# Projection units cut into one to four parts by a cost model, set-up modulation one chunk ahead, and evacuations beside local attention moved to ScalarE

### Which function is being tuned?

```python
u = x * (1.0 + scale[:, None]) + shift[:, None]
proj = u @ w_in
qa, ka, va, ga, qb, kb, vb, gb = jnp.split(proj, SPLIT_OFFSETS, axis=-1)
oa = window_gqa(qa, ka, va, sink, rel_bias) * jax.nn.silu(ga)      # local: 8 heads of 64, 128 keys each side
ob = diff_attention(qb, kb, vb, lq1, lk1, lq2, lk2, subln_w, rel_bias, lambda_init) * jax.nn.silu(gb)
h = jnp.concatenate([oa, ob], axis=-1) @ w_out
return layer_norm(ALPHA * x + gate[:, None] * h, ln_g, ln_b)
...
# diff_attention, 4 heads, two maps of head width 64 each, all keys:
logits = jnp.einsum('bqhmd,bkhmd->bhmqk', qb, kh).astype(jnp.float32) * (HEAD_DIM ** -0.5)
p = jax.nn.softmax(logits + bias[None, :, None], axis=-1)
w = p[:, :, 0] - lam * p[:, :, 1]
return jnp.einsum('bhqk,bkhe->bqhe', w.astype(vh.dtype), vh)
```

### What does the change do?

Five things. A matmul unit is now given as a range (lo, hi) of eighths and may be split over 1, 2, 3 or 4 steps, whatever a recursive search with a model of a step's duration picks; a step gets a part of at most one unit. In the set-up, ScalarE and VectorE modulate chunk c + 1 before they evacuate keys and values of chunk c. The local keys and values of chunk 0 move from tile 0 to tile 3 of the first head, the keys and values of the second head's chunk 0 from tile 7 to tile 0, and units KA, VA, QA that share a tile with local steps are held until step 8. In a step that holds a unit of transposes (X, OT, WT), the filler goes in front of the products. Evacuations of K, Q, QA (and V of the prompt) that fall into a local step are done by ScalarE in place of VectorE.

```diff
@@ -159,14 +160,16 @@
             if p == 0 and h < 3:
                 T = 8 * h + t
                 if last:
-                    units += kv(0, h + 1, 0) + qg(0, h + 1, 0)
+                    units += (kv(0, h + 1, 0) if h else []) + qg(0, h + 1, 0)
                 else:
                     units += visit((0, t + 1), Unit('Q', p=0, h=h, c=t + 1), Unit('G', p=0, h=h, c=t + 1),
                                    Unit('K', p=0, h=h + 1, c=t + 1), Unit('V', p=0, h=h + 1, c=t + 1))
                 if T > 0 and not (T % 3 == 1 and T > 3):
                     units += turn(xchunk.pop(0))
-                if T % 3 == 0:
-                    units += kva(0, T // 3)
+                if T == 0:
+                    units += kv(0, 1, 0)
+                elif T % 3 == 0:
+                    units += (kva(0, 0) if T == 3 else []) + kva(0, T // 3)
                 elif T % 3 == 1:
                     if T > 3:
                         local = (0, T // 3 - 1)
@@ -214,12 +217,17 @@
                         if t == 3:
                             units += kva(1, 4, 1, 16)
                         units += ga(1, t)
+                        for u in units[-4:]:
+                            u.late = 12 if t > 0 else 0
                     for c in cs:
                         units += kv(1, h + 1, c)
                 elif t > 0:
                     units += row(1, 4, 14)
             if local is not None:
                 ot.late = 17
+                for u in units:
+                    if u.kind in ('KA', 'VA', 'QA'):
+                        u.late = 8
             segs.append((ph, p, h, t, local, units))
     tail = [Unit('OT', parts=1, p=1, h=3, c=3)] + row(1, 4)
     return segs, tail
...
@@ -246,40 +254,65 @@
             steps.append(Step('main', ph=ph, p=p, h=h, t=t, g=g, gi=gi, first=g == 0, last=g == npair - 1, near=near))
         n = len(steps) - s0
         filler += [[] for _ in range(n)]
-        spread(units, s0, n, filler)
+        spread(units, steps[s0:], s0, filler)
     P.n = len(steps)
     filler += [[] for _ in range(TAIL)]
     for k, u in enumerate(tail):
-        filler[P.n + 9 + 2 * k] = [(u, part) for part in range(u.parts)]
+        filler[P.n + 9 + 2 * k] = [(u, 0, 8)]
     for k, pieces in enumerate(filler):
-        for u, part in pieces:
-            if part == 0:
+        for u, lo, hi in pieces:
+            if lo == 0:
                 u.idx = len(P.units)
                 P.units.append(u)
-            if part == u.parts - 1:
+            if hi == 8:
                 u.done = k
     return P
 
 
-def spread(units, s0, n, filler):
+SMALL = {'X': 0.46, 'OT': 0.23, 'WT': 0.23}
+SPLIT = {1: (0, 8), 2: (0, 4, 8), 3: (0, 3, 6, 8), 4: (0, 2, 4, 6, 8)}
+def spread(units, steps, s0, filler):
+    n = len(steps)
     late = sorted([u for u in units if u.late], key=lambda u: u.late)
-    queue = [(u, k) for u in units if u.late == 0 for k in range(u.parts)]
-    pace = sum(u.parts for u in units) / (n - 1.0)
-    credit = 0.0
-    for s in range(n):
-        credit += pace
-        if late and s >= late[0].late and (not queue or (queue[0][1] == 0 and queue[0][0].late == 0)):
-            u = late.pop(0)
-            queue[0:0] = [(u, k) for k in range(u.parts)]
-        while queue and credit >= 0.999:
-            here = filler[s0 + s]
-            if here and here[-1][0] is not queue[0][0]:
-                break
-            here.append(queue.pop(0))
-            credit -= 1.0
-    assert not queue and not late, (len(queue), len(late), n)
+    early = [u for u in units if not u.late]
+    def cost(s, work):
+        st = steps[s]
+        base, least = (1.0, 2.25) if st.kind == 'loc' else (1.55, 2.6 if st.first else 2.15)
+        return max(base + work, least) + 0.1 * work * work
+    @lru_cache(maxsize=None)
+    def best(i, j, s):
+        if s == n:
+            return (0.0, None) if i == len(early) and j == len(late) else (1e9, None)
+        found = (cost(s, 0.0) + best(i, j, s + 1)[0], (None, 1))
+        which = 1 if j < len(late) and s >= late[j].late else 0
+        u = late[j] if which else early[i] if i < len(early) else None
+        if u is not None:
+            for k in ((1,) if u.kind in SMALL else SPLIT):
+                if s + k > n:
+                    continue
+                total = sum(cost(s + a, SMALL.get(u.kind, 0.2175 * (SPLIT[k][a + 1] - SPLIT[k][a]))) for a in range(k))
+                total += best(i + (which == 0), j + which, s + k)[0]
+                if total < found[0] + 1e-9:
+                    found = (total, (which, k))
+        return found
+    i = j = s = 0
+    while s < n:
+        which, k = best(i, j, s)[1]
+        if which is not None:
+            u = late[j] if which else early[i]
+            for a in range(k):
+                filler[s0 + s + a].append((u, SPLIT[k][a], SPLIT[k][a + 1]))
+            i, j = i + (which == 0), j + which
+        s += k
+    assert i == len(early) and j == len(late)
 
 
 def make_tables(P):
...
@@ -432,6 +465,10 @@
             u.tile = u.c if u.p == 0 else 8 + u.c
     for k, (a, b) in enumerate(T.rows):
         assert a.tile == b.tile and a.q == b.q
+    for u in P.units:
+        k = u.done + 1
+        u.by_act = (k < N and P.steps[k].kind == 'loc' and u.kind in ('K', 'Q', 'QA')) or \
+                   (k < N and P.steps[k].kind == 'loc' and u.kind == 'V' and u.p == 0)
     T.tiles = []
     for k, (a, b) in enumerate(T.rows):
         if not T.tiles or T.tiles[-1].tile != a.tile:
...
@@ -694,9 +731,10 @@
                                 start=(dc == 0), stop=(dc == 7))
             return ins
 
-        def v_matmuls(pe, out, ur, blks):
-            for i in blks:
-                for dc in range(8):
+        def v_matmuls(pe, out, ur, eighths):
+            for k in eighths:
+                i = k // 2
+                for dc in range(4 * (k % 2), 4 * (k % 2) + 4):
                     ins = pe.matmul(out=out[:, i * 128:(i + 1) * 128], lhsT=ur[:, dc * 512 + i * 128:dc * 512 + (i + 1) * 128],
                                     rhs=Wkv[:, dc * 256 + 128:dc * 256 + 256],
                                     start=(i == 0 and dc == 0), stop=(dc == 7), skip_group_check=True)
...
@@ -786,12 +824,18 @@
                 act.copy(out=mrow[:, 1024:2048], in_=psA[0:2, 1024:2048]).then_inc(S['mra'], 1)
                 act.wait_ge(S['modd'], 1)
                 act.wait_ge(S['pset'], 3)
-                for c in range(8):
+                def modulate(c):
                     act.wait_ge(S['tr'], 2 * c + 2)
                     for dc in range(4, 8):
                         ins = act.activation(out=chunk(c, dc), in_=psA_b[:, dc * 512:(dc + 1) * 512],
                                              func=AF.Identity, bias=shf[:, dc:dc + 1], scale=s1p[:, dc:dc + 1])
                     ins.then_inc(S['ua'], 1)
+                modulate(0)
+                for c in range(8):
+                    if c < 7:
+                        modulate(c + 1)
                     act.wait_ge(S['vp'], c + 1)
                     act.copy(out=dap(VA, c * 4 * 130, [[RING * 130, 128], [130, 4], [1, 128]]),
                              in_=dap(psB, 512, [[1536, 128], [128, 4], [1, 128]])).then_inc(S['vd'], 1)
...
@@ -1192,16 +1240,16 @@
                     st = steps[n]
                     if n + 1 < N:
                         logits(n + 1)
-                    ahead = st.first or st.last or st.kind == 'loc'
+                    ahead = st.first or st.last or st.kind == 'loc' or any(u.kind in SMALL for u, lo, hi in filler[n])
                     if not ahead:
                         products(n)
-                    for u, part in filler[n]:
-                        piece(u, part)
+                    for u, lo, hi in filler[n]:
+                        piece(u, lo, hi)
                     if ahead:
                         products(n)
                 else:
-                    for u, part in filler[n]:
-                        piece(u, part)
...
@@ -1228,6 +1276,19 @@
                         act.activation(out=PT[n % 2][:, 1024:2048], in_=psA[:, 1024:2048], func=AF.Exp, bias=bias).then_inc(S['xb'], 1)
                 if n > 0:
                     for u in T.done_at[n - 1]:
+                        if u.by_act:
+                            W.wait_ge('fl', u.idx + 1)
+                            W.wait_ge('fe', u.idx)
+                            W.wait_ge('pv', u.pv)
+                            if u.kind == 'K':
+                                act.copy(out=KT[:, u.pos * 128:u.pos * 128 + 512], in_=psC[:]).then_inc(S['fe'], 1)
+                            elif u.kind == 'V':
+                                act.copy(out=dap(VA, u.pos * 130, [[RING * 130, 128], [130, 4], [1, 128]]),
+                                         in_=dap(psC, 0, [[512, 128], [128, 4], [1, 128]])).then_inc(S['fe'], 1)
+                            elif u.kind == 'Q':
```

(25 more changed lines are left out.)

### Where does the old version spend its time?

The page is one execution under the profiler, slowest core; times in us unless marked ns, Lnnn a source line. Parts: engine busy times, 40 slices in busy tenths (PEclk is TensorE's granted clock), DMA queues, the critical chain, the costliest instruction groups (busy, mean ns, idle before and its releaser), DMA issues.

```text
span 3075.3 us, 77349 instructions; the slowest of 8 cores (3038.8 to 3075.3 us)
## 1 busy us (share of the span) xinstructions
PE 2788.3 (91%) x30327; PEld 1772.4 (58%) x30672; DVE 1263.4 (41%) x2443; ACT 2235.6 (73%) x2408; POOL 288.7 (9%) x336
## 2 busy tenths in 40 slices
PE   6789998999899999989999999999999999889994
PEld 1546556565566565556665666665665665565552
DVE  0223435444445445453445444255222443253444
ACT  1366677777777787768777778777877777868882
POOL 3010001000010000120011110011000000020001
PEclk9778899999999999999999999999999999999997
DMA  9573324223352413333344333444432122142222
GB/s 232 126 152 100 85 69 104 61 53 87 79 113 68 114 50 68 108 100 110 113 137 139 113 125 100 142 134 123 129 115 60 70 84 85 60 154 71 72 78 84
DMA packets 119800, 312.71 MB, mean 102 GB/s; under 512 B 42772, under 2 KB 68756, under 8 KB 97944
## 3 DMA queue, kind: packets, MB, share of 16 engines
q1 hardware_dynamic: 69656, 268.93, 25.5%
q0 software_dynamic: 49792, 38.81, 9.9%
HBM read 283.58 MB, written 62.92 MB: 113 GB/s over the span
## 4 chain that ended last, share of the span: by engine, by line
PE 72%; ACT 10%; issue 9%; DVE 5%; DMA 4%; POOL 0%; SPq 0%; ACTq 0%; DVEq 0%; POOLq 0%
PE ps_psB L1113 27%; PE ps_psA L1076 16%; PE ps_psC L1147 9%; PE ps_psC L1156 6%; ACT sb_PT L1228 6%; PE ps_psC L1184 5%; PE ps_psC L700 5%; ACT sb_PT L1226 2%; DMA sb_XC<-xp 1%; DVE sb_PT L1341 1%; DMA sb_WX<-w_in 1%; DMA utp<-sb_WA 1%; PE ps_psC L1165 1%; DVE sb_OA L1380 1%; DMA sb_WA<-w_ada 1%
## 5 line engine op out<-in xcount | busy, mean ns | idle before, releaser
L1226 ACT ACTIVATE sb_PT<-ps_psA 128x1024 bf16<-128x1024 f32 x832 | 852.2, 1024 | 430.3 <-PE ps_psA L1076 427.1
L1113 PEld LDWEIGHTS ps_psB<-sb_VA,sb_PT 128*128 128x128 bf16 x16384 | 948.5, 98 | 324.9 <-issue 317.3
L1113 PE MATMUL ps_psB<-sb_VA,sb_PT 128*128 128x129 bf16 x16384 | 1124.9, 222 | 4.1 <-DVE sb_OAg L1365 2.1
L1228 ACT ACTIVATE sb_PT<-ps_psA 128x1024 bf16<-128x1024 f32 x832 | 849.4, 1021 | 0.0
L1076 PE MATMUL ps_psA<-sb_QT,sb_KT 64*128 64x512 bf16 x4096 | 678.5, 387 | 92.1 <-ACT sb_PT L1228 76.6
L1076 PEld LDWEIGHTS ps_psA<-sb_QT,sb_KT 64*128 64x128 bf16 x4096 | 195.7, 93 | 471.5 <-issue 413.3
L1156 PE MATMUL ps_psC<-sb_UR,sb_WX 128*128 128x512 bf16 x791 | 205.2, 384 | 25.8 <-DMA sb_WX<-w_in 7.6
L1184 PE MATMUL ps_psC<-sb_WX,sb_OTL 128*128 128x512 bf16 x694 | 181.3, 384 | 23.4 <-DMA sb_OTL<-ot 9.8
L1147 PE MATMUL ps_psC<-sb_UR,sb_Wqg 128*128 128x512 bf16 x660 | 178.8, 389 | 19.5 <-DVE sb_QT L1280 9.8
L700 PE MATMUL ps_psC<-sb_Wkv,sb_UR 128*128 128x128 bf16 x2816 | 183.9, 221 | 8.6 <-DVE sb_KT L1268 8.6
L1226 ACT ACTIVATE sb_PT<-ps_psA,sb_cdiff 128x1024 bf16<-128x1024 f32 x128 | 142.6, 1114 | 61.9 <-PE ps_psA L1076 61.8
(11 more groups left out here) (132 smaller groups left out, 2208.4 us busy)
## 6 DMA issues: line engine op xcount, KB each, us to landing
sb_UR<-uts SPq DMA_DIRECT2D x89, 1024.0 KB, 6.2
sb_UR<-utp SPq DMA_DIRECT2D x46, 1024.0 KB, 5.0
sb_XBF<-xs POOLq DMA_DIRECT2D x16, 1024.0 KB, 13.1
uts<-sb_UR SPq DMA_DIRECT2D x16, 1024.0 KB, 7.9
sb_ZA<-xp SPq DMA_DIRECT2D x32, 512.0 KB, 7.4
yp<-sb_ZA SPq DMA_DIRECT2D x32, 512.0 KB, 2.8
sb_WA<-w_ada SPq DMA_DIRECT2D x8, 1536.0 KB, 15.8
ot<-sb_OS SPq DMA_DIRECT2D x96, 128.0 KB, 1.7
```

The source lines that it names most:

```text
L1113: ins = pe.matmul(out=psB[:, o:o + 129], lhsT=PT[n % 2][:, c0:c0 + 128], rhs=VA[:, pos * 130:pos * 130 + 129], start=(st.first and x == 0 ...
L1226: act.activation(out=PT[n % 2][:, 0:1024], in_=psA[:, 0:1024], func=AF.Exp, bias=bias).then_inc(S['xa'], 1)
L1228: act.activation(out=PT[n % 2][:, 1024:2048], in_=psA[:, 1024:2048], func=AF.Exp, bias=bias).then_inc(S['xb'], 1)
```

### What were the times without the change?

| | |
|---|---|
| time, median of 3 (lowest, highest) | 3053.0 us (3050.24, 3118.79) |
| the profiled execution | 3077.66 us, slowest core's span 3075.3 us |
| spans of the cores in it | 3038.8 to 3075.3 us; clock of cores 0-3 0.967, of 4-7 0.984 |
| TensorE busy | 2788.3 us, 91% |
| ScalarE busy | 2235.6 us, 73% |
| VectorE busy | 1263.4 us, 41% |
| main steps, local steps | 1024, 96 |
| one exponential 128x1024 (line 1226) | 1024 ns, x832; two in a main step |

### What did the forecast say?

TensorE, busy 91% of the span, was taken to bound the kernel, so only its idle time could be won. Terms of 35 + 16 + 8 + 15 = 74 us took 3053 to about 2979 us, 8 times in 10 between 2940 and 3025.

### What happened to the run time?

New time over old: 0.9846, so faster.

| | before | after |
|---|---|---|
| median time of four runs (lowest to highest) | 3051.62 us (3047.71 to 3118.79) | 3003.78 us (3000.66 to 3005.53) |
| ratio | | 0.9846, 95% interval 0.9827 to 0.9866 |
| spans of cores 4 to 7, profiled execution | 3038.8 to 3051.7 us | 2986.9 to 3003.9 us |
| TensorE busy, core 5 | 2776.6 us, 91% | 2779.5 us, 93% |
| start of the first exponential, mean of cores 4 to 7 | 148.4 us | 123.6 us |

The changed kernel is 1.5% faster: 47 us of 3050. One of the four runs before (3118.79 us), and cores 0 to 3 in the profiled execution before (granted clock 0.967 against 0.984 on cores 4 to 7), were in a slower state that every kernel falls into at times, so the ratio leaves that run out and the set-up is compared on cores 4 to 7.

The account below looks back on a forecast made before the run.

Parts of the forecast that it names:

- The search: Main steps: better-fitting filler wins about 35 us of TensorE's 76.6 us of waits for the second exponential.
- Set-up: Set-up chunks: modulating a chunk ahead removes TensorE's 2.3 us of waits in about seven of eight chunks, 16 us.
- transfers are idle in the set-up: Set-up: the reason given why the 16 us can be won, as transfers are idle then and do not bind.
- Local keys out of tile 0: Tile 0: moving the local keys out removes the 7.6 us wait for their weights, booked as 8 us.
- VectorE relieved beside local steps: Local steps: VectorE is late and ScalarE has room for evacuations; perhaps 15 us go.
- the 19.0 us of waits for VectorE's multiplication: Local steps: waits for VectorE's multiplication alone, cited as evidence that VectorE is late; part of the 15 us term's basis.
- Thirds of a unit: Main steps: half a unit overshoots ScalarE, no filler leaves TensorE idle; a third (0.65 us) would just fill the step.
- the 144: Units of transposes (64 X, 32 OT, 48 WT): too short to fill a step, keeping perhaps 35 to 40 us of waits.
- The strongest way to the other side: Evenly filled steps: TensorE and ScalarE wait in turn, 0.1 us in 1,000 steps eats 100 us, about 3080 us.
- two small terms: Set-up modulation a chunk ahead, 16 us, and local keys out of tile 0, 8 us.

### Why was the prediction right in sign and range, and where its sum was off?

The forecast was 2979 us with a range of 2940 to 3025 us; the kernel took 3003.8 us. It is faster, but by 47 us and not by 74 us.

The main cause of the gain is not the new way of cutting units. Three small parts give it: with the set-up reordered, the local keys moved and evacuations beside local steps put on ScalarE, and the units still dealt in halves at an even pace, the kernel took 2998.6 us, ratio 0.9842; the whole change took 3003.8 us, ratio 0.9846. The search and the new place of the transposes cancel: one gave 13 us, the other cost 15 us.

- **Set-up, forecast 16 us, measured 23 us** (done alone: ratio 0.9924). The mechanism was right: TensorE waited about 2.4 us in each chunk for the modulation, which stood behind evacuations that wait for TensorE in turn. The size was low for two reasons. In the mean of cores 4 to 7 these waits came to 19.5 us before and were gone with the reordering alone. And the granted clock rose from 0.86 to 0.93 of 2.4 GHz in the mean of the set-up, where the same matmuls kept TensorE busy for 49.9 us in place of 58.6 us. This agrees with the Trainium skill, TensorE: Matmul & The Clock Gate, section on the HAM clock gate, by which the slower clock is the default and activity of the array releases it. Of the 27 us by which the set-up got shorter, 4 us came back as longer waits for transfers behind it. The forecast's reason that transfers are idle in the set-up holds for its middle only: on core 0 their share of the DMA engines' time was 0.01 from 110 to 130 us, and 0.86 or more up to 100 us. It did no harm: TensorE waited 5.2 us for x there after the change and 6.0 us before (core 4).
- **Local keys out of tile 0, forecast 8 us, measured 14 us** (ratio 0.9924 to 0.9878 when added to the set-up). The term was taken from a core that waited 7.6 us for the weights and had its first exponential late, at 156.7 us. Another core of the same execution, with its first exponential at 147.6 us, waited 14.0 us, and 16.3 us with the faster set-up. The 14 us hold the other moves of units made with it, which no run took apart. Waits for transfers fell by 14 us (25.7 to 11.3 us); the search later brought 9 us of such waits back.
- **VectorE relieved beside local steps, forecast 15 us, measured 11 us** (ratio 0.9878 to 0.9842). TensorE's projection units waited 18 us less for VectorE. But the 19.0 us of waits for VectorE's multiplication, which the forecast named first, stayed: the products' waits for VectorE were 23.2 us without this part and 23.9 us with it. The Trainium skill, TensorEngine Tiling (Array Packing), section PSUM Bottleneck, advises to use both ScalarE and VectorE for evacuation; the 18 us agree with it.
- **The search, forecast 35 us, measured 13 us** (ratio 0.9842 to 0.9798 with products first). Here the step failed. The waits for the exponentials fell even more than forecast, from 96.9 to 48.7 us in the mean of the cores, but a wait that is gone at one place was taken for time won. The units' and transposes' waits for VectorE at the single bank psC rose by 27 us, those for transfers by 9 us and TensorE's busy time by 6 us, while the products' waits fell by 7 us. The 27 us stand in the last steps of the groups (from 0 to 20.2 us) and in the first (from 1.2 to 8.3 us). There the filler is issued in front of the products, and the search filled all 48 last steps, which the even pace had left empty: so a unit meets the bank before the one ahead of it is evacuated. About 18 of the 27 us are waits behind units of gates, whose bank ScalarE's tanh and then VectorE have to read. A rule that kept the first steps empty moved these waits into the last steps and made the kernel 37 us slower, as that filler also hides VectorE's copy of the accumulators (the products' waits for VectorE rose from 17.0 to 50.3 us). No run put the filler of a last step behind its products.
- **Thirds of a unit, on which the search's term rests, were mostly not to be had.** There are 1120 steps, and about 160 of them go to units of transposes (the forecast counted 144; by the matmuls in the trace there are 48 units of transposed outputs of the global heads and not 32; by its own prices the 144 keep 41.6 us of the waits, and not 35 to 40, which is what leaves its 35 us of 76.6). That leaves about 960 steps for 482 matmul units, two for each. In the plan of the changed kernel 277 of them are halved as before, 73 are in three parts, 11 in four, and 121 stand whole in one step. What changed most is the number of steps without filler, from 137 to 23.
- **Transposes in front of the products, forecast nothing, measured a loss of 15 us** (ratio 0.9846 against 0.9798 with that order alone undone; 16 us in the pair with halves). The sum had no term for it. VectorE evacuates a unit in the next step, which takes it 0.99 us for a unit of x. With products first, TensorE works 1.08 us on them and that time passes hidden; with the transposes first, TensorE stands before the full bank, 1.04 us long behind a unit of x and up to 1.3 us behind a gate, and the products queue behind it. The transposes' waits for VectorE went from 19.6 to 51.0 us; the waits for exponentials fell by 11 us in return, so only part of it is lost.

The strongest way to the other side, TensorE and ScalarE waiting for each other in finely filled steps, did not come: waits for exponentials fell and did not rise. The brake was the single bank, which another engine has to empty.

The terms that were forecast came to 61 us where 74 were expected, and the missing term took 15 of them: 46 us, against 47 measured for the whole. That the time still fell well inside the range is in part luck: two small terms were sized too low by 13 us together, which hid part of what was lost. Each of the ratios has an interval of about 0.002 to 0.004 (6 to 13 us) on either side. By the intervals alone only the set-up and the order are clear; for the other three parts the waits and the mean spans of the eight cores say the same (3022.9, 3004.1, 2990.2 and 2976.7 us as the three are added in turn; the second of these comes from another chip).

### What carries over to other kernels?

When filler shares one accumulator bank that another engine empties, its place in the step matters as much as its length: put the independent long work (here 1.08 us of products) between a unit's end and the next unit's start, and count evacuation latency in the model that places units. Look for this in the odd steps too: here the last and first steps of a group had an order of their own, and the new filler in them took 27 us of waits. Do not book a shorter wait on one engine as time won before looking at who is waited for next. In a set-up pipeline, let the evacuating engines do the work that feeds TensorE before the work that waits for TensorE.

### What did the runs show of the hardware?

The clock. In the set-up before, core 4 was granted by turns 0.50 (1.2 GHz; from 102.5 to 105.8 us and from 119.6 to 122.9 us) and 1.00 (2.4 GHz; from 105.9 to 119.5 us and from 123.0 to 129.7 us), while TensorE waited 0.97 and 1.49 us in each chunk. After the reordering it was granted 1.00 without a break from 76 to 123 us, with TensorE 89% busy. In the mean of the set-up that is 0.85 (60 to 150 us) before and 0.94 (60 to 125 us) after. With waits of 0.97 and 1.49 us in every chunk the clock fell back again and again; with these waits closed it stayed at its upper level.

A bank that another engine empties. A unit of gates is read by ScalarE's tanh (0.60 us) and then by VectorE (0.69 us). With a whole such unit in the step before, TensorE waited 1.15 us for the bank, from the end of the next logits on.
